# Experts in groups of four on quarters of TensorE's columns, one extra pass for a crowded expert, seven homes for weights

**Profiler page.** One profiled execution on the slowest core, in us unless ns is written; L12 is line 12 of the kernel. 1 busy time (PEld: TensorE's weight loads), 2 busy tenths in 40 slices (PEclk: granted clock), 3 DMA queues, 4 the chain that ended last, 5 costly groups with the idle time before them and its releaser, 6 DMA issues.

```text
span 791.0 us, 9772 instructions
## 1 busy us (share of the span) xinstructions
PE 756.3 (96%) x3941; PEld 503.5 (64%) x3941; DVE 356.6 (45%) x750; ACT 190.1 (24%) x420; POOL 56.2 (7%) x56
## 2 busy tenths in 40 slices
PE   5999999999999999999989999999999999999996
PEld 3687778776434343434334786788888888885442
DVE  2026566664622121212111776352575565658435
ACT  5013333542411110111011338123031111111002
POOL 2223654000000000000001000000000000000000
PEclk9899999999999999999999999998999999999999
DMA  9897994636959999999999962113156455352401
GB/s 348 266 372 246 356 351 173 222 154 236 375 207 416 415 418 412 417 417 415 416 412 374 369 243 106 58 50 107 35 189 203 150 169 187 133 212 107 160 27 56
DMA packets 76632, 197.25 MB, mean 249 GB/s; under 512 B 3263, under 2 KB 37416, under 8 KB 70184
## 3 DMA queue, kind: packets, MB, share of 16 engines
q1 hardware_dynamic: 75632, 195.37, 65.5%
q0 software_dynamic: 288, 0.41, 0.4%
q10 hardware_dynamic: 664, 0.80, 0.4%
HBM read 195.33 MB, written 1.05 MB: 248 GB/s over the span
## 4 chain that ended last, share of the span: by engine, by line
PE 81%; SPq 8%; DMA 4%; DVE 4%; ACT 2%; issue 1%; ACTq 0%; DVEq 0%
PE ps L1491 17%; PE ps L1213 10%; PE ps L757 8%; PE ps L1552 8%; PE ps L899 8%; PE ps L1287 5%; SPq L573 4%; PE ps L1127 4%; DMA arena<-in_w_up 2%; SPq L579 2%; DMA ring<-in_w_in 2%; PE ps L777 2%; PE ps L910 2%; PE ps L1296 2%; PE ps L1089 2%; PE ps L1099 2%
## 5 line engine op out<-in xcount | busy, mean ns | idle before, releaser
L1213 PE MATMUL ps<-ring,arena 128*64 128x512 f32 x352 | 77.6, 593 | 1.9 <-DMA ring<-in_w_up 1.8
L899 PE MATMUL ps<-hs,ring 128*128 128x256 f32 (+1 forms) x288 | 69.2, 396 | 3.1 <-DMA ring<-in_w_in 3.1
L899 PEld LDWEIGHTS ps<-hs,ring 128*128 128x128 f32 (+1 forms) x288 | 53.9, 192 | 15.7 <-issue 9.2
L1213 PEld LDWEIGHTS ps<-ring,arena 128*64 128x64 f32 x352 | 25.9, 137 | 52.0 <-issue 52.0
L2822 DVE SCALAR_TENSOR_TENSOR arena<-arena,own_rows,ps 128x256 f32<-128x256 f32 x16 | 7.7, 480 | 111.0 <-ACT arena L1885 111.0
L757 PE MATMUL ps<-hs,ring 128*128 128x256 f32 x240 | 53.1, 380 | 0.3 <-PE ps L757 0.3
L757 PEld LDWEIGHTS ps<-hs,ring 128*128 128x128 f32 x240 | 45.3, 190 | 6.9 <-issue 0.7
L1491 PE MATMUL ps<-ring,hs 128*128 128x256 f32 x176 | 41.7, 380 | 0.9 <-DVE xT L2697 0.9
L1491 PE MATMUL ps<-ring,mixT 128*128 128x256 f32 x176 | 41.7, 380 | 0.0
L1491 PE MATMUL ps<-arena,mixT 128*128 128x256 f32 x176 | 41.6, 379 | 0.0
L1287 PE MATMUL ps<-ring,arena 128*64 128x512 f32 x176 | 40.2, 598 | 1.0 <-issue 0.5
(11 more groups left out here) (490 smaller groups left out, 1260.8 us busy)
## 6 DMA issues: line engine op xcount, KB each, us to landing
ring<-in_w_down SPq DMA_DIRECT2D x23, 1024.0 KB, 19.0
ring<-in_w_gate_up SPq DMA_DIRECT2D x22, 1024.0 KB, 7.3
ring<-in_w_gate SPq DMA_DIRECT2D x20, 1024.0 KB, 16.3
ring<-in_w_up SPq DMA_DIRECT2D x20, 1024.0 KB, 17.5
ring<-in_w_ada SPq DMA_DIRECT2D x5, 3072.0 KB, 14.2
ring<-in_w_down SPq DMA_DIRECT2D x5, 2048.0 KB, 8.0
ring<-in_w_in SPq DMA_DIRECT2D x9, 1024.0 KB, 18.5
ring<-in_w_ada SPq DMA_DIRECT2D x16, 512.0 KB, 10.8
```

Source lines behind the costliest of these rows:

```text
L899: last = pe.matmul(o[0:n, 0:L], lhsT=w[:, k, lo:lo + n], rhs=h[:, k, :], start=k == 0, stop=k == KT - 1)
L1213: last = pe.matmul(ps[WIN * h:WIN * (h + 1), 0, :].rearrange("p (g n) -> p g n", g=2), lhsT=xw[:, u, k, :], rhs=expert_gate_up(2 * n + h, ...
```

**Old kernel.**

- time, median of 3 runs: 792.98 us (792.12 to 793.66)
- the profiled execution, its time and its span: 792.75 us, 791.0 us
- TensorE busy (products): 756.3 us, 96%
- VectorE, ScalarE busy: 356.6 us (45%), 190.1 us (24%)
- mean granted TensorE clock: 0.989
- DMA, mean over the span: 249 GB/s
- chain that ended last: PE 81%, SP's queue 8%, DMA 4%, DVE 4%

**Computes.**

```python
def hierarchical_moe(h, w_group, b_group, w_router, b_router, w_gate, w_up, w_down):
    t = h.reshape(-1, d)                                   # 256 x 1024
    g_logits = (t @ w_group) + b_group                     # 4 groups
    g_sel = jnp.argmax(g_logits, axis=-1)
    ...
    top_v, top_i = lax.top_k(e_logits, TOPK_EXPERT)        # 2 of 8
    w_top = jax.nn.softmax(top_v, axis=-1) * p_group[:, None]
    comb = ...                                             # 256 x 32, two entries a row
    hg = jnp.einsum('nd,edf->nef', t, w_gate)              # 32 x 1024 x 256
    hu = jnp.einsum('nd,edf->nef', t, w_up)
    a = jax.nn.silu(hg) * hu * comb[:, :, None]
    y = jnp.einsum('nef,efd->nd', a, w_down)               # 32 x 256 x 1024

def second_block(x, ...):
    xn = rms_norm_2(h, mix_norm_w)
    proj = jnp.einsum('bsd,de->bse', xn, w_in)             # the next weights, 1024 x 3072
    ...
```

**Modification.** Experts go in groups of four, each on 32 of TensorE's columns, so that a group's rows are 128. There is no sorted copy of the rows: each group picks its own 128 rows by a gather of its own, one round ahead. One expert may have 33 to 64 rows; its second 32 rows are a round of their own (`OVER`), for which its weights are loaded once more, from an address that is computed on the chip. With more than that, a slow loop is taken. The homes are seven: the five of before that need no pieces, and two in the arena. Expert 5 is loaded whole, behind the last product of attention (`pv_done`). The last group's weights come in halves. From the fourth round on TensorE does six 512-column products, whose result nobody reads, before it waits for a group's weights. After the router there is one such product instead of three.

```diff
-TEAMS = EXPERTS // 2
+WIN = 32
+QUADS = EXPERTS // 4
+OVER = QUADS
+ROUNDS = [0, OVER] + list(range(1, QUADS))
-HOMES = SLOTS + 2
+HOMES = SLOTS + 3
+FIRST_LOADS = HOMES - 1
+SEQUENCE = list(range(FIRST_LOADS)) + ["over"] + list(range(FIRST_LOADS, EXPERTS))
+HOME = {e: i % HOMES for i, e in enumerate(SEQUENCE)}
+BEFORE = {e: SEQUENCE[i - HOMES] for i, e in enumerate(SEQUENCE) if i >= HOMES}
...
+            sp.wait_ge(pv_done, 8)
+            load_gate_up(5)
+            load_down(5)
             sp.wait_ge(mo_done, 4)
             load_gate_up(1)
             load_down(1)
-            load_down(5)
-            load_quarter(5, 0, 1)
-            load_quarter(5, 1, 1)
...
-            sp.wait_ge(gather_done, 1)
-            load_quarter(5, 0, 0)
-            sp.wait_ge(gather_done, 1 + KT)
-            load_quarter(5, 1, 0)
-            for team in range(HOMES // 2, TEAMS):
-                sp.wait_ge(gate_up_used, team - HOMES // 2 + 1)
...
+            sp.wait_ge(flags_ready, 2)
+            crowd = sp.value_load(over_i[0:1, 0:1], min_val=0, max_val=EXPERTS - 1)
+            for g, src in enumerate((gate_d, up_d)):
+                sp.dma_start(expert_half("over", g).unsqueeze(1), src[:, bass.ds(crowd, 1), :]
+                             ).then_inc(arrived[HOME["over"]], 16)
...
+            for q in range(1, QUADS):
+                later = [e for e in range(4 * q, 4 * q + 4) if e >= FIRST_LOADS]
+                if q < QUADS - 1:
+                    for e in later:
+                        sp.wait_ge(gate_up_used, round_of(BEFORE[e]) + 1)
+                        load_gate_up(e)
+                        sp.wait_ge(chunk_used, round_of(BEFORE[e]) + 1)
+                        load_down(e)
+                    continue
+                sp.wait_ge(gate_up_used, max(round_of(BEFORE[e]) for e in later) + 1)
+                for half in range(2):
+                    k = slice(half * D, (half + 1) * D)
+                    for e in later:
+                        for g, src in enumerate((gate_d, up_d)):
+                            sp.dma_start(expert_half(e, g)[:, k], src[:, e, k]
+                                         ).then_inc(last_gate_up if half else arrived[HOME[e]], 16)
...
-            stay_warm(3)
+            stay_warm(1)
...
+            def gate_up_tiles(q, tiles):
+
+                for k in tiles:
+                    for g, e in enumerate(experts_of(q)):
+                        at = slice(WIN * g, WIN * (g + 1))
+                        last = pe.matmul(ps[at, 0, :].rearrange("p (g n) -> p g n", g=2), lhsT=xw[:, k, at],
+                                         rhs=expert_gate_up(e, k), start=k == 0, stop=k == KT - 1, skip_group_check=True)
+                return last
...
+            def expert_round(r):
+
+                q, late = ROUNDS[r], r == len(ROUNDS) - 1
+                if r > 2:
+                    stay_warm(6, 0)
+                gate_up_there(q)
+                pe.wait_ge(xw_ready, 2 * r + 1)
+                gate_up_tiles(q, range(4))
+                pe.wait_ge(xw_ready, 2 * r + 2)
+                if late:
+                    pe.wait_ge(last_gate_up, 128)
+                gate_up_tiles(q, range(4, KT)).then_inc(gate_up_used, 1)
+                pe.wait_ge(put_ready, r + 1)
+                turn_puts(q).then_inc(puts_turned, 1)
+                if not late:
+                    gather(r + 1)
+                pe.wait_ge(act_ready, r + 1)
+                pe.wait_ge(puts_taken, r + 1)
+                turn_acts(q).then_inc(acts_turned, 1)
+                down_weights_there(q)
+                pe.wait_ge(acts_taken, r + 1)
+                if not late:
+                    pe.wait_ge(xw_ready, 2 * r + 4)
+                down_half(q, 0).then_inc(low_done, 1)
...
+                down_half(q, 1).then_inc(chunk_used, 1)
...
```

More of the change, by code:

```diff
@@ L45 @@
 FE = 256
-PAIRS = 2 * L
-WIN = 64
-WINDOWS = PAIRS // WIN
-TEAMS = EXPERTS // 2
-COLS = PAIRS + WIN
+WIN = 32
+WINDOWS = L // WIN
+QUADS = EXPERTS // 4
+OVER = QUADS
+ROUNDS = [0, OVER] + list(range(1, QUADS))
+ROUND_OF = {q: r for r, q in enumerate(ROUNDS)}
 HG = 4
@@ L66 @@
 SLOTS = 4
-SLOT_F = KT * 776
+SLOT_F = KT * 768
 ADA_FIRST = 2 * D
@@ L107 @@
 FOR_ACT = {"last_diff": 1, "half_power": 2, "gelu_in": 3}
+DECAYS = {"q": 1, "k": 2, "last": 3, "power root": 4}
 SQUARED = {2: 0, 4: 2, 6: 4}
@@ L110 @@
 GROUP_COLS = 8
-FIRST_TILES = 6
 ROUTE_COLS = GROUP_COLS + EXPERTS
@@ L115 @@
           ("out", 0, 1, 1), ("out", 1, 1, 3)]
-         + [(kind, c, dmas, n % HOMES if kind == "expert" else (n + 2) % SLOTS) for n, (kind, c, dmas) in enumerate(LATE)])
+         + [("expert", e, 2, HOME[e]) for e in SEQUENCE]
+         + [(kind, c, dmas, n % SLOTS) for n, (kind, c, dmas) in enumerate(LATE)])
 SLOT, ARRIVED = {}, {}
@@ L121, with round_of @@
     SLOT[_kind, _c], ARRIVED[_kind, _c] = _slot, _counts[_slot]
-DOWN_THERE = {e: 16 * (e // HOMES + 1) for e in range(EXPERTS)}
-JOINED = (0, 1, 4, 5, 2, 3, 6, 7)
-LAST_IN = [max(e for e in range(EXPERTS) if e % HOMES == s) for s in range(SLOTS)]
+DOWN_THERE = {e: 16 * (1 + sum(HOME[other] == HOME[e] for other in SEQUENCE[:i])) for i, e in enumerate(SEQUENCE)}
+def round_of(e):
+    return ROUND_OF[OVER if e == "over" else e // 4]
+LAST_IN = [max(round_of(e) for e in SEQUENCE if HOME[e] == s) for s in range(SLOTS)]
 PA_ROWS = {}
@@ L232, in build @@
         p_rsum = att_small[:, 80:112].rearrange("p (n b) -> p n b", b=BLK)
-        xsT = cut(0, KT, COLS)
-        xw = cut(4608, 2 * KT, WIN).rearrange("p (u k) n -> p u k n", u=2)
+        home_5, home_6 = cut(0, 3, 2048), cut(6144, 3, 2048)
         mix_down = mixT[:].rearrange("p k t -> p (k t)").rearrange("p (k n) -> p k n", n=D)
[L239 to L261, removed]
+        xw = cut(12288, KT, P)
+        act_g = cut(13312, FE)
+        act_e = cut(13864, FE)
+        pick = cut(14120, BLK, 4, WIN)
+        put = cut(14376, BLK, 4, WIN)
+        act_turned = cut(15888, 2, P)
+        put_turned = cut(16144, L)
+        y_low, y_high = rstd[:].rearrange("p a t -> p (a t)"), cut(14752, 512)
+        pick_over, put_over = (tri[:, 64 * i:64 * i + 64].rearrange("p (b r) -> p b r", b=BLK) for i in range(2))
+        rank = sb("rank", [P, BLK, EXPERTS])[:]
+        w_all = sb("w_all", [P, BLK, EXPERTS])[:]
+        rank_over, w_over = tri[:, 128:130], tri[:, 130:132]
+        zeros = sb("zeros", [P, 8])[:]
+        col_no = cut(13600, L + 1)
+        strict = cut(15760, P)
         route = cut(14752, 624)
@@ L1188, in _ @@
                       skip_group_check=True).then_inc(rank_done, 1)
-            stay_warm(3)
-            def gather():
-                pe.wait_ge(htr_taken_a, 4)
-                for b in range(BLK):
[L1195 to L1200, removed]
-                    if b == 0:
-                        last.then_inc(gather_done, 1)
@@ L1205, in gate_up @@
-            def gate_up(n, u, first=False, late=False):
-                for k in range(KT):
-                    if first and k in (0, FIRST_TILES):
-                        pe.wait_ge(first_windows, 1 if k == 0 else 2)
-                    if late and k == KT // 2:
-                        last_halves_there()
-                    for h in range(2):
-                        last = pe.matmul(ps[WIN * h:WIN * (h + 1), 0, :].rearrange("p (g n) -> p g n", g=2),
-                                         lhsT=xw[:, u, k, :], rhs=expert_gate_up(2 * n + h, k),
-                                         start=k == 0, stop=k == KT - 1)
-                return last
@@ L1218, in turn, with experts_of, rows_of, gather_tiles @@
-            def turn(u):
-                for b in range(BLK):
-                    pe.transpose(ps[:, 1, FE + b * P:FE + (b + 1) * P], put[:, u, b].rearrange("p h r -> p (h r)"), ident[:])
+            stay_warm(1)
+            def experts_of(q):
+                return ("over",) if q == OVER else range(4 * q, 4 * q + 4)
+            def rows_of(q):
+                return slice(0, WIN if q == OVER else P)
+            def gather_tiles(q, tiles):
+                for j in tiles:
+                    for b in range(BLK):
+                        rhs = pick_over[:, b, :] if q == OVER else pick[:, b].rearrange("p e r -> p (e r)")
+                        at = (j % 4) * P
+                        last = pe.matmul(ps[:, 2 + j // 4, at:at + rhs.shape[1]], lhsT=tok[:, b, j * P:(j + 1) * P],
+                                         rhs=rhs, start=b == 0, stop=b == BLK - 1)
+                return last
@@ L1222, in turn, with turn_acts, down_half @@
+            def turn_acts(q):
+                n = rows_of(q).stop
                 for f in range(2):
-                    last = pe.transpose(ps[:, 1, f * P:(f + 1) * P], act_e[:, f * P:(f + 1) * P], ident[:])
+                    last = pe.transpose(ps[:, 1, f * P:f * P + n], act_e[0:n, f * P:(f + 1) * P], ident[0:n, 0:n])
                 return last
-            def down(n, u):
-                for h in range(2):
```

(190 more changed lines are left out.)

429 lines of the change are left out of this document (110 added, 319 removed).

**Effect.** Slower: a run takes 1.5% more time than it did.

| | before | changed |
|---|---|---|
| time, median (10 runs each) | 796.07 us (792.12 to 799.12) | 807.99 us (803.8 to 811.2) |
| the profiled execution, its time and its span | 792.75 us, 791.0 us | 804.23 us, 802.3 us |
| mean granted TensorE clock | 0.989 | 0.976 |
| TensorE busy (products) | 756.3 us | 740.0 us |

The changed kernel is slower: its time is 1.0153 of the time before (95% interval 1.0124 to 1.0183), some 12 us. The median of before is 796.07 us here and 792.98 us at the start because the seven runs that came to the first three lie between 792.77 and 799.12 us.

A forecast was written before the change was run, and what follows sets the result against it. The prediction took the expert stage as bound by its stream of weights. Terms +7.6, -7.6, -12 and +3 us end the stream some 9 us earlier; 793 - 9 + 1 gave about 784.5 us, range 778 to 791.

The forecast's parts named there:

- the stage ends with its stream of weights: Expert stage: once TensorE has caught up it waits for weights, so the weight loads set when the stage ends.
- 17.66 us: Expert stage: read from the chain of waits as TensorE's wait for weights, for one load.
- halves TensorE's expert time: Expert products: four products of 32 columns should run side by side; in a stream-bound stage that alone gives little.
- more than half of each round: Expert rounds: TensorE was to idle for more than this share, six products or not; reason for the clock's 1 us.
- the seventh home and the earlier first round (...) should close the gap of 210 to 230 us: Early expert stage: no windows, a short gather and 128 columns help close the weight stream's gap, minus 12 us.
- the 33rd load (plus 7.6 us): Weight stream: it now loads a 33rd expert, which adds 7.6 us.
- expert 5's early load (minus 7.6 us): Weight stream: expert 5 moves into 170 to 180 us, where the rings stand still, saving 7.6 us.
- 3 us or so of new gap: Before the last four experts: their loads wait for the gate and up of the group before, plus about 3 us.
- The path to the other side that the prediction named: Slower case: late first round, 33rd load not paid back, 3 us gap, cold products; about 798 us, chance of slower 0.09.
- a loss of 1 us for the clock: Whole kernel: 1 us taken off the gain for a lower TensorE clock after idle stretches.

**Why the prediction was wrong.**

The forecast was 784.5 us, with 778 to 791 as its range; the kernel took 807.99 us. The frame held, and the account of the gaps failed. (The forecast's own terms, 793 - 9 + 1, give 785.0 us.)

**The main cause.** The stream of weights was to lose 12 us of idle time and gain 3. It gained 11.8 us instead (from 184 to 462 us the DMA rings that carry the weights rest 24.5 us, against 12.7 before), because buffers for weights came free too late at two places: behind an extra round of TensorE for the crowded expert, and ahead of the last group. The first product of the second block, which waits for the load behind the last expert's, came 13.9 us later. With the last group's first three experts waiting for their own buffers only, the kernel took 796.42 us, 1.0017 of the time before. With three quarters of the extra round's products left out it took 798.17 us (1.0038), and with both 789.66 us (0.9917), where the changed kernel has 1.0153.

**Right: in the changed kernel the stage ends with its stream of weights.** The second block's first product comes at 452.17 us, after a wait of 2.80 us for its load. Two limits belong to this. In the kernel before, that load ended only 0.43 us behind TensorE's own work (438.30 us), so the two were nearly tied. And with both of the larger gaps removed, TensorE's work sets the start and no longer a load. One reading behind this step was off, without harm: 17.66 us is the time from one load's issue to its landing, while TensorE waited 1.73 us for it:

```profile
407.36 0.61 PE L1213 MATMUL ps<-hs,arena 128*64 128x512 f32 x1 [1.73 <-DMA arena<-in_w_up]
```

**Right for the products, not for the round: four products of 32 columns run side by side, which "halves TensorE's expert time".** The gate and up products of four experts take 7.00 us, where those of two took 6.89 us. The Trainium skill, "TensorEngine Tiling (Array Packing)", section Theoretical Speedup, gives up to four times for 32 columns; this trace agrees, with 64 products in the time of 16. In the same trace one expert alone takes as long as four: 6.98 us. But a whole round of four, with its own gather of 3.6 us and its sums, takes 19.1 us (249.83 to 268.9 us), where two teams took 26.3 us (245.52 to 271.81 us). So TensorE does not idle "more than half of each round" either: from 268 to 397 us it is busy for 105.85 of 129 us, and for 84.98 us when the six repeated products are left out.

**Wrong: "the seventh home and the earlier first round (...) should close the gap of 210 to 230 us", minus 12 us.** This step failed mainly because the extra round was priced by its bytes only and not by TensorE's time. It runs ahead of experts 4 to 7 and takes TensorE from 230.83 to 249.83 us, 19.0 us, with its gather for the next round, its down products and its sums. Expert 10 waits for the home of expert 4, whose gate and up products therefore end at 256.83 us. From 184.5 us up to then the homes admit eight loads (experts 1, 3, 4, the extra one, 6, 7, 8, 9): 8 x 7.6 = 61 us of stream in 72 us of time. So the gap was not closed but split, 218 to 230 and 254 to 268 us: the rings rest 14.1 us from 184 to 270 us, where it had been 12.3. Leaving out three quarters of the extra round's products, with every load kept, closed the stretch at 254 us (6.9 us of rest became 0.5) and gave back about 9 us.

The extra round is not the whole of it. The stretch at 218 us (4.6 us of rest) stayed in every run, with 3.1 us at the least. There expert 6 waits for the first round: for its gate and up products, which end at 218.75 us, and for its down products, which end at 227.18 us. The gate and up loads of experts 7 to 9 were issued from 227.65 us on, behind expert 6's down load, though the products that free their buffers had ended at 218.75 us as well. No run tried another order.

**Not borne out: the 33rd load (plus 7.6 us) and expert 5's early load (minus 7.6 us).** Expert 5 did move into the idle time at 170 us (215 GB/s there, none before). But in front of expert 10 the stream waits for TensorE and not for bytes, so the 33rd load fell into time that was idle anyway; this is inferred, from a second copy. Loading the extra expert a second time gave a ratio of 1.0127 (1.0052 to 1.0202), not above the changed kernel's 1.0153. The two terms cancel in the sum, so they did no harm to it.

**Wrong in size: "3 us or so of new gap" ahead of the last four.** It measured 10.3 us (397.6 to 408 us); the forecast gives no working for its 3 us. All four of the last group's loads wait for the gate and up products of experts 24 to 27, though three of them go to homes that the round of experts 20 to 23 had left. The wait is as long as those products, 9.59 us here; a pass at the full clock takes 7.00 us, so by estimate the gap would have been over twice the forecast even then. They start at the lower clock, after a wait of 4.2 us: their first take 1.03 us where later ones take 0.59, and the granted clock of 397 to 408 us is 0.76 in the mean, a mix of 1.2 and 2.4 GHz. The Trainium skill, "TensorE: Matmul & The Clock Gate", section HAM oscillation, tells of tiles that each start cold behind a wait for data; this trace agrees, with 8.8 us for the gate and up products of the fifth to the seventh round and 9.59 us for these, against 7.0 us for a warm pass. With the last group's first three loads waiting for their own homes only, some 11 us came back from this one wait.

**How the misses divide.** Against the kernel before, the wait of the last group is nearly all of the loss (10.3 us of new gap, the early part only 1.8 us worse). Against the forecast, the early gap is the larger miss (13.8 us, the late one 7.3), and the extra round's 6.9 us are about half of it. The path to the other side that the prediction named, a first round too late to close the early gap, came about in part, at 218 us; the rest of the early miss came through the extra round, which the prediction did not name.

**The six repeated products** were taken as nearly worthless, and a loss of 1 us for the clock was put in. Without them the kernel took 810.63 us, a ratio of 1.0206 (1.0153 to 1.0259): no gain from leaving them out, and no effect that stands clear of the interval. The lower clock shows in the late gap, with 2.6 us (9.59 against 7.00). In the kernel with both larger gaps removed the six end at 416.51 us, while the last gate and up loads, issued by 401.0 us, took at most 12.6 us to land; there they may cost some us, and no run tried it.

**What to carry to other kernels.**

In a stage that a stream of loads bounds, a faster engine brings little by itself; ask for each load which buffer it goes to, which product frees that buffer and when, and add up the idle time of the queue that follows. A wait written once for a group (the maximum over its members) gives away what the members' own waits would have allowed: here 11 us for three buffers whose last gate and up products had ended some 31 us before (375.9 and 406.95 us). And a side pass of a packed engine must be priced by its time on the engine, here that of a full round (19.0 us against 19.1), not by its share of the bytes.

**What the runs showed of the hardware.**

One expert's gate and up products on 32 columns take 6.98 us, four experts' side by side 7.00 us: at this size the quarters do not slow each other by an amount that shows. And more bytes can be free in a stage that runs at 417 GB/s for most of its length: the extra expert's 3.15 MB, loaded a second time, went into stretches in which the changed kernel's queue was stopped (DMA shares of 0.61 and 0.51 rose to 0.77 and 0.89), and the ratio to the kernel before was 1.0127 (1.0052 to 1.0202) in place of 1.0153.
